# Sixteen meta rows side by side, and half-partition scores in turn, in the attention layer of a deep network

## What was changed

The transposes of the sixteen meta rows (of the latents, of the units 4 to 7, and of P) are written together ahead of those of the full tiles. For units 0 to 3 the scores of both heads are made in one function: all products over 128 partitions, those of the meta queries, then the rotary products with the two heads in turn, then the rotary products of the meta queries; the semaphore's order follows. The values of units 0 to 3 take both heads' full tiles first and the meta rows of both behind them. Unit 0's transposes of queries and keys, and the sink scores, are left as they were but for where they are written.

```diff
@@ -290,7 +290,8 @@
         nr_sq, nr_var, nr_rs, nr_in = (Sig(sem(n), NR) for n in ("nr_sq", "nr_var", "nr_rs", "nr_in"))
         TU = [(i, u, j) for i, u in NR for j in range(3 if u < 4 else 2)]
         tu_mm, tu_in = Sig(sem("tu_mm"), TU), Sig(sem("tu_in"), TU)
-        es_mm = Sig(mm_seg.sem, [(u, j, t) for u in U8 for j in range(2) for t in range(2 if j else 3)], mm_seg)
+        es_mm = Sig(mm_seg.sem, [(u, j, t) for u in U8 for j, t in (
+            [(0, 0), (1, 0), (0, 1), (1, 1), (0, 2)] if u < 4 else [(0, 0), (0, 1), (0, 2), (1, 0), (1, 1)])], mm_seg)
         es_exp = then(nega_e, U8, range(2), range(3))
         es_max, sk_exp, ep_in = sig("es_max", U8, range(2)), sig("sk_exp", range(4, 8), range(2)), sig("ep_in", U8, range(2))
         tp_mm = sig("tp_mm", U8, range(2), range(3))
@@ -1022,10 +1023,11 @@
                 b, gone = eb.take(("lT", s, j), lT_in(s, j))
                 if gone:
                     e.wait_ge(*gone)
-                for t in range(3):
-                    nt = 16 if t == 2 else 128
-                    last = e.transpose(b[:, t * 128:t * 128 + nt], lat[0:nt, t, a0 + j * 128:a0 + (j + 1) * 128],
-                                       ident[0:nt, 0:nt])
+                e.transpose(b[:, 256:272], lat[0:16, 2, a0 + j * 128:a0 + (j + 1) * 128], ident[0:16, 0:16])
+            for j in range(n // 128):
+                for t in range(2):
+                    last = e.transpose(eb["lT", s, j][:, t * 128:(t + 1) * 128],
+                                       lat[:, t, a0 + j * 128:a0 + (j + 1) * 128], ident)
                 last.then_inc(*lT_mm.up(s, j))
 
         def tensor_rows(e, name, u, wv, cols, evict, evict_m, done):
@@ -1100,52 +1102,72 @@
             if i and u > 4:
                 return
             e.wait_ge(*nr_in(i, u))
-            for j in range(3 if u < 4 else 2):
+            if u > 3:
+                for j in range(2):
+                    b, gone = eb.take(("tu", i, u, j), tu_in(i, u, j))
+                    if gone:
+                        e.wait_ge(*gone)
+                    e.transpose(b[:, 256:272], U[0:16, 2, j, 0:128], ident[0:16, 0:16])
+                for j in range(2):
+                    for t in range(2):
+                        last = e.transpose(eb["tu", i, u, j][:, t * 128:(t + 1) * 128], U[:, t, j, 0:128], ident)
+                    last.then_inc(*tu_mm.up(i, u, j))
+                return
+            for j in range(3):
                 b, gone = eb.take(("tu", i, u, j), tu_in(i, u, j))
                 if gone:
                     e.wait_ge(*gone)
-                for t in range(2):
+                for t in range(2 if u else 3):
                     s = U[:, t, j, 0:128] if j < 2 else UR[:, t].rearrange("p j d -> p (j d)")
                     last = e.transpose(b[:, t * 128:(t + 1) * 128], s, ident)
-                if u == 0 or u > 3:
-                    nt = 16 if u else 128
-                    s = U[0:nt, 2, j, 0:128] if j < 2 else UR[0:nt, 2].rearrange("p j d -> p (j d)")
-                    last = e.transpose(b[:, 256:256 + nt], s, ident[0:nt, 0:nt])
                 last.then_inc(*tu_mm.up(i, u, j))
 
-        def tensor_even_scores(e, u, j):
-            i, wide = u % 2, u >= 4
-            q, kn = QN[i][:, j, :], KN[i][:, j, :]
-            if wide:
-                kn = KN[0][:, (2 * (u - 4) + j) // 4, :]
-            if j == 0:
-                e.wait_ge(*tu_in(0, u, 1 if wide else 2))
-                e.wait_ge(*tu_in(1, min(u, 4), 1 if wide else 2))
-            for t in range(2):
-                q0 = 128 * t
+        def tensor_latent_scores(e, u):
+
+
+            i = u % 2
+            q, qr, kr = QN[i], QR[i], KR[i]
+            pr = [slice(64 * j, 64 * j + 64) for j in range(2)]
+            e.wait_ge(*tu_in(0, u, 2))
+            e.wait_ge(*tu_in(1, u, 2))
+            for j, t in each(range(2), range(2)):
                 b, gone = eb.take(("es", u, j, t), es_exp(u, j, t))
                 if gone:
                     e.wait_ge(*gone)
-                e.matmul(b[:, 0:272], q[:, q0:q0 + 128], kn, start=True, stop=False)
-                if wide:
-                    last = e.matmul(b[:, 0:272], identb, swm[:, t, :], start=False, stop=True)
-                else:
-                    pr = slice(64 * j, 64 * j + 64)
-                    last = e.matmul(b[:, 0:272], QR[i][pr, q0:q0 + 128], KR[i][pr, :], start=False, stop=True)
-                last.then_inc(*es_mm.up(u, j, t))
+                e.matmul(b[:, 0:272], q[:, j, t * 128:t * 128 + 128], KN[i][:, j, :], start=True, stop=False)
+            m, gone = eb.take(("es", u, 0, 2), es_exp(u, 1, 2))
+            if gone:
+                e.wait_ge(*gone)
+            for j in range(2):
+                e.matmul(m[mrows(j), 0:272], QM[:, j, u, :], KN[i][:, j, :], start=True, stop=False)
+            for t, j in each(range(2), range(2)):
+                e.matmul(eb["es", u, j, t][:, 0:272], qr[pr[j], t * 128:t * 128 + 128], kr[pr[j], :], start=False,
+                         stop=True).then_inc(*es_mm.up(u, j, t))
+            for j in range(2):
+                last = e.matmul(m[mrows(j), 0:272], QM[pr[j], 2, u, :], kr[pr[j], :], start=False, stop=True)
+            last.then_inc(*es_mm.up(u, 0, 2))
+
+        def tensor_sink_scores(e, u, j):
+
+            i, kn = u % 2, KN[0][:, (2 * (u - 4) + j) // 4, :]
+            if j == 0:
+                e.wait_ge(*tu_in(0, u, 1))
+                e.wait_ge(*tu_in(1, 4, 1))
+            for t in range(2):
+                b, gone = eb.take(("es", u, j, t), es_exp(u, j, t))
+                if gone:
+                    e.wait_ge(*gone)
+                e.matmul(b[:, 0:272], QN[i][:, j, t * 128:t * 128 + 128], kn, start=True, stop=False)
+                e.matmul(b[:, 0:272], identb, swm[:, t, :], start=False, stop=True).then_inc(*es_mm.up(u, j, t))
             if j == 0:
                 b, gone = eb.take(("es", u, 0, 2), es_exp(u, 1, 2))
                 if gone:
                     e.wait_ge(*gone)
                 for x in range(2):
-                    kx = KN[0][:, (2 * (u - 4) + x) // 4, :] if wide else KN[i][:, x, :]
-                    e.matmul(b[mrows(x), 0:272], QN[i][:, x, 256:272] if wide else QM[:, x, u, :], kx, start=True, stop=False)
+                    e.matmul(b[mrows(x), 0:272], QN[i][:, x, 256:272], KN[0][:, (2 * (u - 4) + x) // 4, :], start=True,
+                             stop=False)
                 for x in range(2):
-                    if wide:
-                        last = e.matmul(b[mrows(x), 0:272], identb[:, 0:16], swm[:, 2, :], start=False, stop=True)
-                    else:
-                        pr = slice(64 * x, 64 * x + 64)
-                        last = e.matmul(b[mrows(x), 0:272], QM[pr, 2, u, :], KR[i][pr, :], start=False, stop=True)
+                    last = e.matmul(b[mrows(x), 0:272], identb[:, 0:16], swm[:, 2, :], start=False, stop=True)
                 last.then_inc(*es_mm.up(u, 0, 2))
 
         def tp_in(u, j, kt):
@@ -1153,29 +1175,37 @@
 
         def tensor_even_turn_p(e, u, j):
             e.wait_ge(*ep_in(u, j))
+            r = mrows(j)
             for kt in range(3):
                 nk = 16 if kt == 2 else 128
-                rk = slice(0, nk)
                 b, gone = eb.take(("tp", u, j, kt), tp_in(u, j, kt))
                 if gone:
                     e.wait_ge(*gone)
-                for t in range(3):
-                    nq, r = (16, mrows(j)) if t == 2 else (128, slice(0, 128))
-                    last = e.transpose(b[rk, t * 128:t * 128 + nq], es[j][r, t, kt * 128:kt * 128 + nk], ident[r, r])
+                e.transpose(b[0:nk, 256:272], es[j][r, 2, kt * 128:kt * 128 + nk], ident[r, r])
+            for kt in range(3):
+                nk = 16 if kt == 2 else 128
+                for t in range(2):
+                    last = e.transpose(eb["tp", u, j, kt][0:nk, t * 128:t * 128 + 128],
+                                       es[j][:, t, kt * 128:kt * 128 + nk], ident)
                 last.then_inc(*tp_mm.up(u, j, kt))
 
-        def tensor_even_values(e, u, j):
-            b, gone = eb.take(("ev", u, j), ev_in(u, j))
-            if gone:
-                e.wait_ge(*gone)
-            for kt in range(3):
-                rk, x = slice(0, 16 if kt == 2 else 128), j if u < 4 else (2 * (u - 4) + j) // 4
-                v = VM[rk, x, :] if u == 0 and kt == 2 else vb[u % 2 if u < 4 else 0][rk, kt, x, :]
-                e.wait_ge(*tp_in(u, j, kt))
-                if kt == 2 and 0 < u < 4:
+        def tensor_even_values(e, u, js):
+
+            for j in js:
+                b, gone = eb.take(("ev", u, j), ev_in(u, j))
+                if gone:
+                    e.wait_ge(*gone)
+                x = j if u < 4 else (2 * (u - 4) + j) // 4
+                for kt in range(2):
+                    e.wait_ge(*tp_in(u, j, kt))
```

(23 more changed lines are left out.)

## What the kernel has to compute

```python
def mla_mixer(c_q, c_kv, k_pe, g_q_lat, g_kv_lat, w_uq, w_ukv, g_qn, g_kn, cos, sin):   # 8 heads, 272 rows
    q = jnp.einsum('btr,rhd->bhtd', rms_norm(c_q, g_q_lat), w_uq)         # 128 + 64 wide
    kv = jnp.einsum('btr,rhd->bhtd', rms_norm(c_kv, g_kv_lat), w_ukv)
    k_nope, v = kv[..., :MLA_NOPE], kv[..., MLA_NOPE:]
    ...
    q, k = rms_norm(q, g_qn), rms_norm(k, g_kn)
    q = jnp.concatenate([q[..., :MLA_NOPE], apply_rope(q[..., MLA_NOPE:], cos, sin)], axis=-1)
    k = jnp.concatenate([k[..., :MLA_NOPE], apply_rope(k[..., MLA_NOPE:], cos, sin)], axis=-1)
    s = jnp.einsum('bhqd,bhkd->bhqk', q, k) * scale
    o = jnp.einsum('bhqk,bhkd->bhqd', jax.nn.softmax(s, axis=-1), v)

def even_layer(z, w_in, ...):
    c_q, c_kv, k_pe, q_s, k_s, v_s, gate = split_cols(z @ w_in, EVEN_SPLITS)
    y_a = mla_mixer(...)                        # latent heads
    y_b = swa_mixer(q_s, k_s, v_s, ...)         # window of 128 with a sink, 8 heads of 128
    return (jnp.concatenate([y_a, y_b], -1) * jax.nn.silu(gate)) @ w_out
```

## Baseline

| | before |
|---|---|
| median of three runs | 1905.73 us (1897.95 to 1906.45) |
| profiled execution | 1902.08 us, span 1900.3 us |
| granted TensorE clock | 0.998 of full speed |
| TensorE busy | 1867.7 us, 98% |
| VectorE busy | 606.9 us, 32% |
| ScalarE busy | 432.4 us, 23% |
| GpSimd busy | 60.8 us, 3% |
| matmuls of the scores over 128 partitions (line 1129) | x64, 21.7 us |
| matmuls of the scores over 64 partitions (line 1134) | x32, 11.6 us |
| values of the meta rows (line 1177, 16 partitions) | x32, 11.5 us |

### Its profile

The page is one execution under the profiler, slowest core; times in us unless marked ns, Lnnn a source line. Parts: engine busy times, 40 slices in busy tenths (PEclk is TensorE's granted clock), DMA queues, the critical chain, the costliest instruction groups (busy, mean ns, idle before and its releaser), DMA issues.

```text
span 1900.3 us, 20864 instructions
## 1 busy us (share of the span) xinstructions
PE 1867.7 (98%) x8529; PEld 1015.0 (53%) x8537; DVE 606.9 (32%) x1501; ACT 432.4 (23%) x954; POOL 60.8 (3%) x61
## 2 busy tenths in 40 slices
PE   9999999999999999999999999999999999999999
PEld 8888754443444333455434434433365656458874
DVE  3665433111111103145211111100525465434652
ACT  2322211100100001242100001000134433207770
POOL 0000000000000000000000000000100000001110
PEclk9999999999999999999999999999999999999999
DMA  9433459999999999326999999999630312231521
GB/s 382 181 134 149 155 200 400 424 427 428 428 428 429 428 428 424 145 97 245 410 422 429 428 428 428 428 429 428 268 120 39 133 62 116 89 134 45 222 104 51
DMA packets 42640, 529.40 MB, mean 279 GB/s; under 512 B 4592, under 2 KB 8208, under 8 KB 10544
## 3 DMA queue, kind: packets, MB, share of 16 engines
q1 hardware_dynamic: 39728, 515.39, 65.4%
q10 hardware_dynamic: 2816, 12.65, 1.7%
HBM read 523.80 MB, written 4.23 MB: 278 GB/s over the span
## 4 chain that ended last, share of the span: by engine, by line
PE 88%; DMA 7%; DVE 3%; ACT 1%; SPq 0%; issue 0%; POOL 0%; ACTq 0%; DVEq 0%; POOLq 0%
PE ps L202 36%; PE ps L689 20%; PE ps L712 10%; PE ps L721 5%; PE ps L659 4%; DMA ring<-in_wu 3%; DMA ring<-in_wg 3%; PE ps L1177 1%; PE ps L1340 1%; PE ps L1164 1%; PE ps L1129 1%; PE ps L654 1%; PE ps L571 1%; PE ps L698 1%; PE ps L988 1%; DMA ring<-in_w_bc 1%
## 5 line engine op out<-in xcount | busy, mean ns | idle before, releaser
L689 PE MATMUL ps<-ring,work 128*64 128x512 f32 x1792 | 393.4, 593 | 3.9 <-DMA ring<-in_wu 2.4
L202 PE MATMUL ps<-xl,ring 128*128 128x256 f32 (+3 forms) x1344 | 294.3, 378 | 1.1 <-DVE xl L2290 0.9
L202 PEld LDWEIGHTS ps<-xl,ring 128*128 128x128 f32 x1344 | 246.2, 192 | 41.0 <-issue 2.3
L689 PEld LDWEIGHTS ps<-ring,work 128*64 128x64 f32 x1792 | 128.3, 137 | 261.1 <-issue 253.4
L202 PE MATMUL ps<-ring,xl 128*128 128x256 f32 (+2 forms) x672 | 202.8, 459 | 2.1 <-DVE work L2273 1.1
L712 PE MATMUL ps<-ring,work 128*64 128x512 f32 x896 | 199.3, 596 | 2.3 <-ACT work L1565 2.3
L202 PE MATMUL ps<-ring,big 128*128 128x512 f32 x448 | 196.7, 595 | 2.9 <-ACT ring L1844 2.4
L2138 DVE TENSOR_TENSOR work<-work,ps 128x512 f32<-128x512 f32 x32 | 22.0, 688 | 524.7 <-PE ps L689 524.7
L202 PEld LDWEIGHTS ps<-ring,xl 128*128 128x128 f32 x672 | 125.5, 190 | 70.1 <-issue 57.2
L202 PEld LDWEIGHTS ps<-ring,big 128*128 128x128 f32 x448 | 83.7, 190 | 104.2 <-issue 101.0
L712 PEld LDWEIGHTS ps<-ring,work 128*64 128x64 f32 x896 | 61.5, 137 | 117.5 <-issue 114.3
(11 more groups left out here) (368 smaller groups left out, 1673.5 us busy)
## 6 DMA issues: line engine op xcount, KB each, us to landing
ring<-in_wg SPq DMA_DIRECT2D x56, 2048.0 KB, 18.1
ring<-in_wu SPq DMA_DIRECT2D x56, 2048.0 KB, 21.0
ring<-in_wd SPq DMA_DIRECT2D x56, 2048.0 KB, 23.3
xl<-in_wg SPq DMA_DIRECT2D x8, 2048.0 KB, 18.1
xl<-in_wu SPq DMA_DIRECT2D x8, 2048.0 KB, 23.2
xl<-in_wd SPq DMA_DIRECT2D x8, 2048.0 KB, 27.7
ring<-in_w_odd SPq DMA_DIRECT2D x8, 2048.0 KB, 8.8
ring<-in_w_xz SPq DMA_DIRECT2D x7, 2048.0 KB, 17.0
```

Of the source, the lines that this page charges most:

```text
L202: i = e.matmul(bout, lhs(k), rhs(k), start=start and k == ks[0], stop=stop and k == ks[-1])
L689: last = e.matmul(b[64 * j:64 * j + 64, :], x[:, 4 * a + k, 64 * j:64 * j + 64], w[:, 4 * j + k, :], start=a + k == 0, stop=a + k == 4)
```

## Expected

TensorE seemed to bound the latent score stage, but VectorE's chain was taken to close the latent loop. Gains of 4 (latent pairs), 4.5 (sink pairs) and 0.8 us (latents' transposes), about 9 of 1905.73, gave 1897 us, range 1888 to 1906.

## Timing with the edit

The kernel needs nearly the same time, 0.2% less.

| | before | after |
|---|---|---|
| median | 1902.41 us (15 runs, 1897.79 to 1906.45) | 1897.55 us (15 runs, 1894.37 to 1903.29) |
| ratio | | 0.998, 95% interval 0.997 to 0.9989 |
| profiled execution, span | 1900.3 us | 1895.7 us |
| mean granted TensorE clock | 0.998 | 0.995 |

The account below looks back on a forecast made before the run.

Parts of the forecast that it names:

- mostly inside the values, for ScalarE's copies of the turned P: Latent pairs: where TensorE will wait once its work is shorter; no cost in time was given for these waits.
- Little reaches the end in the first three latent pairs: Latent loop: 2.9 us less TensorE work per pair, but about 0.5 us gained, because the loop closes over VectorE.
- The score stage: Scores of one latent head pair: 6.26 us before, estimated at 4.5 us after.
- The first head's maxima: Latent pairs: ready some 0.5 us later after the score stage's start, since that head's meta scores now come last.
- The two halves of 64 partitions run at once: Latent scores: wide passes need 3 us if so, 4 if not; if not, the kernel takes about 1909 us.
- Time is lost where passes over the whole array and over a part of it alternate: Latent score stage: the rest of its 6.26 us, beyond the 4 or 3 us the wide passes need.
- The last latent pair: The latent pair with long projections behind it: may keep 2.5 us of the gain.
- The sink pairs: Scores unchanged; two turns of P and one of the queries give about 1.1 us per pair, 4.5 over four.
- A turn of P: Transposes of P: 0.35 us less for each turn, from 1.55 us.
- The latents' transposes: Transposes of the latents: a gain of 0.8 us.
- The sum: Whole kernel: 4 us from latent pairs, 4.5 from sink pairs, 0.8 from latents' transposes, about 9 us of 1905.73.

## Afterwards

### Why the prediction was right about the time, and where it was not

The forecast was a gain of about 9 us, from a median of 1905.73 us (three runs) to 1897 us; measured were 1902.41 before (15 runs) and 1897.55 us after, a gain of 4.9. That 1897 was met so closely is luck: the starting time was taken 3.3 us too high and the gain 4 us too large. The gain comes from the sink pairs (pairs of window heads, 4 to 7) and the last latent pair. The sum without disturbance was sized about right, and a loss that the prediction had no term for took about half of it back.

- **Main cause of the outcome: the saved TensorE time in the latent pairs (0 to 3) turned into idle time, and the clock fell behind it.** In each of pairs 0 to 2 TensorE now waits 0.7 us and 2.04 us; in the changed kernel's trace the granted clock then stood at 0.50 (1.2 GHz) for several us in pairs 0 and 2, the sixteen passes of a gate took 6.1 and 6.7 us and not 3.9, and the two pairs took 32.0 and 36.2 us, where before the change they took 28.9 and 33.0. With the longer of the two gaps filled by nine useless matmuls, and nothing else altered, the clock stayed at 1.00, the pairs took 28.7, 28.7 and 32.9 us, and the kernel 1891.61 us: 6 us less than the changed kernel. The prediction saw the waits ("mostly inside the values, for ScalarE's copies of the turned P") and gave them no cost; that step failed.
- **Little reaches the end in the first three latent pairs: right, but held by another engine.** The forecast was that of 2.9 us less of TensorE work per pair only 0.5 would reach the end, because VectorE's chain of softmax, norms and rope closes the loop. The score stage went from 6.26 to 4.18 us (4.5 was forecast), yet an undisturbed pair gained 0.2 us (28.92 to 28.72). The first head's maxima came 0.53 us later after the stage's start, as forecast (0.5). VectorE's rope still ends 0.4 us ahead of TensorE's turn of the keys; the wait is for ScalarE's copies of the second head's turned P, which came 17.05 us after the stage's start (16.53 before) and behind which now both heads' meta products stand. In ScalarE's order the squares of the keys, a table load of 1.28 us and a gate stand ahead of them; copies moved ahead of these were not tried.
- **The two halves of 64 partitions run at once: right.** Their 32 matmuls were 11.6 us busy before and 4.8 us after. In one pair eight of them took 2.6 us before, in alternation with passes over the whole array, and 1.11 after; eight passes of the same width over the whole array took 1.93 after, so the halves do run beside each other. The Trainium skill's "TensorE: Matmul & The Clock Gate", section "Part 3: Packing small matmuls — row/col tiling", says that products in different row groups of the array run concurrently; the 1.11 us agree with the Trainium skill.
- **Time is lost where passes over the whole array and over a part of it alternate: right.** The eight passes over the whole array, whose work did not change, took 2.5 us in alternation and 1.93 among their like.
- **The last latent pair: right in kind, too small.** It gained 38.78 - 35.15 = 3.6 us; 2.5 was forecast. About 0.3 of it come from the transposes of the next unit's queries and keys: with the scores, turns and values of the latent pairs as before, this pair took 38.51 us.
- **The sink pairs: right in kind, too small.** From pair 4 to the end 5.8 us were gained (1.8, 1.6, 1.0 and 1.3), and 4.5 forecast. In the third of them TensorE now waits 0.7 us for VectorE. A turn of P (the transposes of one head's weights) that stands alone fell by 0.52 us (1.48 to 0.96) and not by 0.35; a second one lies beside the values' small product in front of it. With the latent pairs as before, and only the new order of transposes in the latents, the units 4 to 7 and the sink pairs' P left, the kernel took 1895.72 us against 1903.06 before.
- **The latents' transposes: wrong.** 0.8 us were forecast; the stretch ahead of pair 0 gained 0.1 us where the clock held (51.57 to 51.45). TensorE waits there for ScalarE's copies (1.6 us in all, 1.2 before) and for VectorE ahead of the keys (2.0 us, as before).
- **The sum.** Undisturbed, the trace gives 0.1 + 0.2 + 0.2 + 0.2 + 3.6 + 5.8, about 10 us, where 9 was forecast. That the two lie so close is in part luck: terms taken too large (the transposes of the latents, the first three pairs) offset terms taken too small (the last latent pair, the sink pairs). As it stands the latent half of the change is worth less than nothing: by itself it took 1905.54 us, 0.17% over the kernel before (interval 0.06% to 0.29%).

### What to carry to other kernels

Ahead of speeding up TensorE in a loop, ask how far the next engine in the loop is behind it, and look at every engine's order of work: here VectorE was about 1 us behind and ScalarE's copies came later still, so of some 3 us saved per pair most became idle time. Idle time on TensorE is not free, even off the path: the matmuls behind a gap may run at half the clock, as they did here behind gaps of 2 us. Sorting work by the shape that it takes in the array does pay where TensorE sets the pace, as in the sink pairs, from about 26 us to between 24.4 and 24.7 each.

### What the runs showed of the hardware that was not expected

- Waits of 2.04 us, with 0.7 us of waiting some 6 us ahead of them, were followed by half clock in two of three latent pairs, in pairs 0 and 2 of one trace and 1 and 2 of another; the third pair, with the same waits, kept 1.00. With the longer wait filled and the one of 0.7 us left, all three pairs kept 1.00 in two traces. A wait of 2.0 us in one piece ahead of pair 0's keys was followed by half clock and a loss of 1.7 us in two traces (53.15 and 53.25 us up to pair 0) and by no loss in three others that had it (51.57, 51.45 and 51.46).
- Where the clock fell, a pair took 1.6 to 3.3 us longer.
- Small transposes of P over 16 partitions ran beside a product over 16 partitions in front of them: the three began at 1570.89, together with the values' last product, and the full ones behind both at 1571.54.
